# Softmax attention of a hybrid block: which operand of the value product is stationary, and where the probabilities are normalised

## The chip, the cores and the metric

The kernel runs on all 8 cores of one Trainium2 chip (two dies of four cores). A time is the device time of the slowest core for one launch, in microseconds (us). Each core computes 256 of the 2048 rows of the sequence; no core talks to another.

## The reference, cut to what matters

One layer: a norm, one input projection, two groups of heads side by side (sliding-window softmax attention with sinks, and a gated linear attention, GLA), an output projection, and a gated FFN. The change lies in the softmax attention.

```python
def swa_sink_attention(q, k, v, sinks, valid):
    ...
    s = jnp.einsum('bnqhgd,bnkhd->bnhgqk', qb, keys).astype(jnp.float32) * scale
    s = jnp.where(mask[None, :, None, None, None, :], s, NEG_INF)
    sink = sinks.astype(jnp.float32).reshape(SWA_KV_HEADS, SWA_GROUP)[None, None, :, :, None]
    m = jnp.maximum(jnp.max(s, axis=-1), sink)
    p = jnp.exp(s - m[..., None])
    denom = jnp.sum(p, axis=-1) + jnp.exp(sink - m)
    p = p / denom[..., None]
    o = jnp.einsum('bnhgqk,bnkhd->bnqhgd', p.astype(vals.dtype), vals)
...
mix = jnp.concatenate([swa_out.astype(hn.dtype), gla_out], axis=-1) @ w_out[l]
```

There are 8 query heads of 64 and 2 key/value heads; a chunk of 64 queries sees its own chunk of keys (64), and 80 others (the chunk before and 16 meta tokens).

## The kernel before, in words

Everything is float32. Large products are made from split operands: ScalarE rounds an operand to a high part (`..._hi`), VectorE subtracts to get the low part (`..._lo`), and TensorE runs three passes (L331 to L333). Small products of attention and GLA are plain float32 products; the profile shows each of them as two records. A float32 transpose is one record.

The order on every engine is written out by hand in `build`: one list of calls per engine, tied by semaphores. Each engine works its list in order, so an instruction that waits holds up all that stand behind it. The weights come in units of 128x1024 through three `stage` tiles (SyncE), ScalarE and VectorE split them, and the split tiles go round a ring whose slots TensorE frees.

The stage that the change touches first lies at about 57 to 88 us. Attention is worked in four slots s = 0 to 3: a slot is one of the core's two tiles of 128 rows (s // 2) and four of the eight heads (s % 2). For each slot:

- TensorE `scores(s)` (L696) makes the scores of the four heads; VectorE `row_max(s)` (L703, L708, L711) the negated maximum; ScalarE `exps(s)` (L716, L720) the exponentials `probs` with their row sums.
- TensorE `prob_transposes(s)` (L733, L735) turns the eight blocks of `probs` into one PSUM bank for the own keys (B_PTOWN) and one for the 80 others (B_PTPREV); ScalarE `own_probs` (L742) and VectorE `prev_probs` (L749) copy them out as `pt_own` and `pt_prev`.
- TensorE `weighted_values(s)` (L764, L766) multiplies with `values`, into the bank B_PTOWN again; VectorE `attention_out(s)` (L772, L774, L780) makes sum and reciprocal, and copies the result out, scaled, to `mix_swa`. The next slot's transposes wait for this copy (`swa_out`), since they write the same bank.

Between these stand, on TensorE, the key projections of further tiles for GLA (`key_proj`, two halves per tile, from `wkg_hi`), and on VectorE the work for them: `key_out` (L488, L492), `split_xt_lo` (L410), `split_x` (L435, L439), `rank_rest` (L529), `log_decay` (L559).

Later, at about 203 us, `mix_transposes(0)` and `(1)` (L1013) turn the eight 128x128 blocks of `mix_swa` into two banks; `mix_split_hi` and `mix_split_lo` (L1018, L1023) split them for the output projection (`out_unit`). `mix_transposes(2)` and `(3)` do the same for the GLA half.

## Time and profile before

| | us |
|---|---|
| median of 3 timed runs | 423.1 |
| lowest, highest | 422.45, 424.31 |
| span of the profiled execution, slowest core (core 0) | 425.1 |
| spans of its other cores | 416.1 to 423.5 |
| attention stage, from the first transposes to the decay sums | 57.28 to 87.16 |
| transposes of `mix_swa` | 202.72 to 203.6 |

The execution that was profiled has no timed figure of its own; its span, 2.0 us above the median of the timed runs, stands for it. All rows and stage times are those of core 0 in that execution, in us from the start of its span. The end of a TensorE record is modelled and lies behind the start of its follower; the step from one start to the next is what a record costs.

### The profile page before, as it was taken

What the parts mean: (1) busy time and instruction counts of PE and PEld (TensorE: products, weight loads), DVE (VectorE), ACT (ScalarE), POOL (GpSimd) and SP (SyncE); (2) the same over time, 40 slices, a digit from 0 to 9 for tenths busy, and PEclk for the clock granted to TensorE, in tenths of its full rate; (3) what the DMA queues carried; (4) which work ended last, traced back from release to release, by engine and by line L of the source; (5) the groups of instructions that cost most, each with busy time, mean ns of one, the idle gap of its engine ahead of it and who ended that gap; (6) DMA issues with size and microseconds to landing.
All of it is one profiled execution on the core that took longest, in us unless ns stands there. A gap on an engine that the chain in (4) does not pass through costs nothing.

```text
span 425.1 us, 5959 instructions; the slowest of 8 cores (416.1 to 425.1 us)
## 1 busy us (share of the span) xinstructions
PE 406.2 (96%) x2299; PEld 343.4 (81%) x2299; DVE 253.4 (60%) x368; ACT 222.5 (52%) x347; POOL 25.2 (6%) x48
## 2 busy tenths in 40 slices
PE   5987899999989999999999999999999999999993
PEld 2876888889979988878888888888888888888982
DVE  3554668667867875565886757446445445545515
ACT  3565356667587763665545455434434433534403
POOL 0010001002111220020010000000000000000001
PEclk8899799999999999999999999999999999999998
DMA  6997902426545624042545677556555566555302
GB/s 149 283 299 178 338 10 100 150 100 197 146 152 200 195 75 176 16 166 81 164 124 186 167 240 223 173 195 202 176 187 191 187 198 194 161 199 194 94 0 99
DMA packets 20906, 69.77 MB, mean 164 GB/s; under 512 B 2704, under 2 KB 2960, under 8 KB 20880
## 3 DMA queue, kind: packets, MB, share of 16 engines
q1 hardware_dynamic: 20880, 69.41, 52.0%
q8 instruction: 18, 0.29, 0.3%
q14 instruction: 8, 0.07, 0.0%
HBM read 68.35 MB, written 1.05 MB: 163 GB/s over the span
## 4 chain that ended last, share of the span: by engine, by line
PE 84%; DMA 9%; DVE 2%; ACT 2%; issue 1%; SPq 0%; POOLq 0%; POOL 0%; DVEq 0%; ACTq 0%
PE bank L331 25%; PE bank L333 24%; PE bank L332 24%; DMA stage<-in_w 7%; DMA x_in<-in_x 1%; PE bank L1148 1%; PE bank L766 1%; DVE w_lo L325 1%; PE bank L764 1%; ACT w_hi L310 1%; PE bank L609 1%; PE bank L627 1%; PE bank L696 1%; PE bank L538 0%; PE bank L1095 0%
## 5 line engine op out<-in xcount | busy, mean ns | idle before, releaser
L323 DVE TENSOR_TENSOR w_lo<-stage,w_hi 128x1024 fp32r<-128x1024 f32 x48 | 58.8, 1224 | 49.5 <-ACT w_hi L308 49.3
L308 ACT ACTIVATE w_hi<-stage 128x1024 fp32r<-128x1024 f32 x48 | 51.0, 1062 | 62.6 <-PE bank L333 53.7
L331 PE MATMUL bank<-w_hi,xo_lo 128*128 128x512 f32 (+1 forms) x192 | 72.9, 380 | 4.5 <-DVE w_lo L325 4.5
L333 PE MATMUL bank<-w_hi,xo_hi 128*128 128x512 f32 (+1 forms) x192 | 71.6, 373 | 0.0
L332 PE MATMUL bank<-w_lo,xo_hi 128*128 128x512 f32 (+1 forms) x192 | 71.5, 372 | 0.0
L323 DVE TENSOR_TENSOR wkg_lo<-stage,wkg_hi 128x1024 fp32r<-128x1024 f32 x26 | 32.7, 1256 | 30.1 <-ACT wkg_hi L308 30.1
L331 PEld LDWEIGHTS bank<-w_hi,xo_lo 128*128 128x128 f32 x192 | 36.8, 192 | 12.5 <-issue 4.2
L333 PEld LDWEIGHTS bank<-w_hi,xo_hi 128*128 128x128 f32 x192 | 36.8, 191 | 6.4
L332 PEld LDWEIGHTS bank<-w_lo,xo_hi 128*128 128x128 f32 x192 | 36.9, 192 | 6.0
L308 ACT ACTIVATE wkg_hi<-stage 128x1024 fp32r<-128x1024 f32 x26 | 27.6, 1060 | 26.7 <-PE bank L333 24.0
L331 PE MATMUL bank<-wkg_hi,xo_lo 128*128 128x512 f32 (+1 forms) x96 | 36.7, 382 | 4.4 <-ACT q_sb L809 4.4
L331 PE MATMUL bank<-wkg_hi,xt_lo 128*128 128x272 f32 (+1 forms) x128 | 39.2, 306 | 0.0
L332 PE MATMUL bank<-wkg_lo,xt_hi 128*128 128x272 f32 (+1 forms) x128 | 38.6, 302 | 0.0
L333 PE MATMUL bank<-wkg_hi,xt_hi 128*128 128x272 f32 (+1 forms) x128 | 38.6, 302 | 0.0
L333 PE MATMUL bank<-wkg_hi,xo_hi 128*128 128x512 f32 (+1 forms) x96 | 35.9, 374 | 0.0
L332 PE MATMUL bank<-wkg_lo,xo_hi 128*128 128x512 f32 (+1 forms) x96 | 35.9, 374 | 0.0
L331 PE MATMUL bank<-w_hi,xt_lo 128*128 128x512 f32 (+1 forms) x88 | 32.7, 372 | 0.0
L333 PE MATMUL bank<-w_hi,xt_hi 128*128 128x512 f32 (+1 forms) x88 | 32.6, 370 | 0.0
L332 PE MATMUL bank<-w_lo,xt_hi 128*128 128x512 f32 (+1 forms) x88 | 32.5, 370 | 0.0
L325 DVE SCALAR_TENSOR_TENSOR w_lo<-stage,n,w_hi 128x512 fp32r<-128x512 f32 x32 | 22.6, 749 | 15.2 <-ACT w_hi L310 15.0
L310 ACT ACTIVATE w_hi<-stage,n 128x512 fp32r<-128x512 f32 x32 | 21.4, 715 | 9.8 <-DMA stage<-in_w 8.7
L331 PEld LDWEIGHTS bank<-wkg_hi,xt_lo 128*128 128x128 f32 x128 | 24.1, 188 | 1.6 <-issue 0.6
(202 smaller groups left out, 740.1 us busy)
## 6 DMA issues: line engine op xcount, KB each, us to landing
stage<-in_w SPq DMA_DIRECT2D x87, 512.0 KB, 4.5
x_in<-in_x SPq DMA_DIRECT2D x16, 512.0 KB, 4.3
xt_in<-in_xt SPq DMA_DIRECT2D x15, 512.0 KB, 4.9
stage<-in_w SPq DMA_DIRECT2D x6, 256.0 KB, 8.0
xt_in<-in_xt SPq DMA_DIRECT2D x4, 256.0 KB, 7.3
x_own<-in_x SPq DMA_DIRECT2D x2, 512.0 KB, 9.4
out<-x_own SPq DMA_DIRECT2D x4, 256.0 KB, 2.4
stage<-in_w SPq DMA_DIRECT2D x2, 408.0 KB, 6.1
```

What stands on the lines that cost most here:

```text
L308: ins = nc.scalar.activation(hi, stage[n % STAGE][:, c], ACT.Copy)
L310: ins = nc.scalar.activation(hi, stage[n % STAGE][:, c], ACT.Copy, scale=n1[:, k:k + 1])
L323: ins = nc.vector.tensor_tensor(lo, stage[n % STAGE][:, c], hi.bitcast(F32), ALU.subtract)
L325: ins = nc.vector.scalar_tensor_tensor(out=lo, in0=stage[n % STAGE][:, c], scalar=n1[:, k:k + 1], in1=hi.bitcast(F32), op0=ALU.mult, op1=A ...
L331: nc.tensor.matmul(o, a_l, b_h, start=first, stop=False)
L332: nc.tensor.matmul(o, a_h, b_l, start=False, stop=False)
L333: return nc.tensor.matmul(o, a_h, b_h, start=False, stop=last)
L609: nc.tensor.matmul(bank[:, B_DECAY, :], later, la[:], start=g == 0 and i == 0, stop=False, skip_group_check=True)
L627: nc.tensor.matmul(bank[:, B_DECAY, :], rest, la[:], start=False, stop=False, skip_group_check=True)
L696: ins = nc.tensor.matmul(o, q_sb[r, 2 * hs_ + j, c * CH:(c + 1) * CH], windows[r, c * PREV:c * PREV + WIN], start=c != 0, stop=True)
L764: ins = nc.tensor.matmul(o, pt_own[:, head, q], values[0:CH, c + 1, v], start=False, stop=True)
L766: nc.tensor.matmul(o, pt_prev[:, head, q], values[:, c, v], start=True, stop=False)
```

## The change

- The value product swaps its operands. Before, a 64-column block of `pt_own` or `pt_prev` is stationary and 64 columns of `values` move; the result has the queries on the partitions. Now `values` of one key/value head is stationary, and the transposed probabilities of that head's two query heads (2 x 64 columns) move; the result has the head dimensions on the partitions. Per slot: 16 products with 64 moving columns become 8 with 128. The four with 80 rows come first, then the four with 64 rows.
- The division moves ahead of the transposes. `normalize(s)` makes sum and reciprocal on VectorE and multiplies `probs` (128x576) in place; `prob_transposes` waits for it (`norm_ready`) and no longer for `exp_done`.
- `attention_out` becomes a plain copy of 128x256, into `mix_swa` laid out as the output projection reads it. `mix_transposes` for the softmax half go away; `mix_split_hi` and `mix_split_lo` read `mix_swa` in SBUF. The host reorders the rows of `w_out` to match.
- On TensorE `scores(s + 1)` now stands ahead of `prob_transposes(s)`. On VectorE `row_max(s + 1)` stands ahead of `prev_probs(s)`, and `key_out(3)` ahead of `normalize(1)`.

```diff
         def prob_transposes(pe, s):
-            pe.wait_ge(exp_done, s + 1)
+            pe.wait_ge(norm_ready, s + 1)
...
-            for head in range(4):
-                v = slice((head // 2) * DH, (head // 2 + 1) * DH)
-                for own in range(2):
-                    for i in range(2):
-                        c = 2 * (s // 2) + i
-                        q = slice(i * CH, (i + 1) * CH)
-                        o = bank[q, B_PTOWN, head * DH:(head + 1) * DH]
+            for own in range(2):
+                for i in range(2):
+                    c = 2 * (s // 2) + i
+                    q = slice(i * CH, (i + 1) * CH)
+                    for g in range(2):
+                        d, heads = slice(g * DH, (g + 1) * DH), slice(2 * g, 2 * g + 2)
+                        o = bank[d, B_PTOWN, 0:2 * P].rearrange("p (j q) -> p j q", j=2)[:, :, q]
                         if own:
-                            ins = nc.tensor.matmul(o, pt_own[:, head, q], values[0:CH, c + 1, v], start=False, stop=True)
+                            ins = nc.tensor.matmul(o, values[0:CH, c + 1, d], pt_own[:, heads, q], start=False, stop=True,
+                                                   skip_group_check=True)
                         else:
-                            nc.tensor.matmul(o, pt_prev[:, head, q], values[:, c, v], start=True, stop=False)
+                            nc.tensor.matmul(o, values[:, c, d], pt_prev[:, heads, q], start=i == 0, stop=False,
+                                             skip_group_check=True)
...
+        def normalize(dve, s):
+            r = s % 2
             dve.wait_ge(exp_done, s + 1)
...
+            nc.vector.tensor_tensor(probs[:], probs[:], rden[:, r, :].unsqueeze(2).to_broadcast([P, 4, WIN]),
+                                    ALU.mult).then_inc(norm_ready, 1)
...
-            o = mix_swa[:, t, :].rearrange("p (g s j d) -> p g s j d", g=2, s=2, j=2)[:, :, r, :, :]
-            nc.vector.tensor_tensor(o, bank[:, B_PTOWN, 0:4 * DH].rearrange("p (g j d) -> p g j d", g=2, j=2),
-                                    rden[:, r, :].rearrange("p (g j) -> p g j", g=2).unsqueeze(3)
-                                    .to_broadcast([P, 2, 2, DH]), ALU.mult).then_inc(swa_out, 1)
+            o = mix_swa.rearrange("p (k t q) -> p k t q", k=4, t=OWN)[:, 2 * hs_:2 * hs_ + 2, t, :]
+            nc.vector.tensor_copy(o, bank[:, B_PTOWN, 0:2 * P].rearrange("p (j q) -> p j q", j=2)).then_inc(swa_out, 1)
...
+        def mix_source(i):
+
+            return mix_swa[:, i * HALF:(i + 1) * HALF] if i < 2 else bank[:, B_MIX[i - 2], :]
...
                 for s in range(4):
-                    prob_transposes(pe, s)
                     if s < 3:
                         scores(pe, s + 1)
+                    prob_transposes(pe, s)
                     key_proj(pe, EDGE + 1 + s, 0)
...
-                mix_transposes(pe, 0)
-                mix_transposes(pe, 1)
...
+    w_out = np.concatenate([w_out[h * DH:(h + 1) * DH] for j in range(4) for h in (j, 4 + j)] + [w_out[HALF:]])
```

TensorE in slot 1, after the first half of the key projection, at `weighted_values(1)`; each printed product is two records in the profile. Before:

```order
L766 MATMUL bank<-values,pt_prev 64x64 x2
L764 MATMUL bank<-values,pt_own 64x64 x2
L766 MATMUL bank<-values,pt_prev 64x64 x2
L764 MATMUL bank<-values,pt_own 64x64 x2
L766 MATMUL bank<-values,pt_prev 64x64 x2
```

Now:

```order
L767 MATMUL bank<-pt_prev,values 64x2x64 x4
L764 MATMUL bank<-pt_own,values 64x2x64 x4
```

Eight pieces that alternate have become two.

VectorE from the product that follows the first `rank_rest` to `split_x(0)`, slots 0 and 1. L529 and L410 are for the key projections, L749 is `prev_probs`, L703 to L711 `row_max`. Before:

```order
L529 TENSOR_TENSOR rank_t<-bank,rank_t 16x256
L410 TENSOR_TENSOR xt_lo<-xt_in,xt_hi 128x1024
L749 COPY pt_prev<-bank 80x512
L703 TENSOR_REDUCE smax<-bank 128x4
L708 SCALAR_TENSOR_TENSOR nmax<-smax,nsink 128x4
L711 TENSOR_TENSOR esink_in<-nmax,nsink 128x4
L772 TENSOR_TENSOR denom<-rowsum,esink 128x4
L774 RECIPROCAL rden<-denom 128x4
L780 TENSOR_TENSOR q_tok<-bank,rden 128x2x128
L488 TENSOR_SCALAR kk<-bank,rstd 128x256
L492 TENSOR_SCALAR glr<-bank,rstd 128x3x16
L435 CAST x_hi<-x_in 128x1024
```

Now, from the end of `row_max(1)`:

```order
L749 COPY pt_prev<-bank 80x512
L488 TENSOR_SCALAR kk<-bank,rstd 128x256
L492 TENSOR_SCALAR glr<-bank,rstd 128x3x16
L774 TENSOR_TENSOR denom<-rowsum,esink 128x4
L776 RECIPROCAL rden<-denom 128x4
L778 TENSOR_TENSOR probs<-probs,rden 128x576
L788 COPY q_tok<-bank 128x2x128
L435 CAST x_hi<-x_in 128x1024
```

The key output L488, L492 has moved ahead of sum and reciprocal, and the multiply of `probs` stands between these and the copy.

VectorE again, slots 2 and 3, now: `own_kdecs` (L585) and then to `prev_probs(3)`.

```order
L585 TENSOR_TENSOR gk_own<-gk_own,gb 128x512
L410 TENSOR_TENSOR xt_lo<-xt_in,xt_hi 128x1024
L529 TENSOR_TENSOR rank_t<-bank,rank_t 16x256
L774 TENSOR_TENSOR denom<-rowsum,esink 128x4
L776 RECIPROCAL rden<-denom 128x4
L778 TENSOR_TENSOR probs<-probs,rden 128x576
L788 COPY q_tok<-bank 128x2x128
L488 TENSOR_SCALAR kk<-bank,rstd 128x256
L492 TENSOR_SCALAR glr<-bank,rstd 128x3x16
L749 COPY pt_prev<-bank 80x512
```

Sum and reciprocal stood at the same place before, for the scaled copy of slot 2; now they are those of slot 3, and the transposes of slot 3 stand behind the multiply and the copy.

## Rows read from the trace of the kernel before

**Rows 1.** The page, parts 1 and 4: TensorE's busy time, and shares of the chain.

```profile
PE 406.2 (96%) x2299; PEld 343.4 (81%) x2299; DVE 253.4 (60%) x368; ACT 222.5 (52%) x347; POOL 25.2 (6%) x48
...
PE 84%; DMA 9%; DVE 2%; ACT 2%; issue 1%; SPq 0%; POOLq 0%; POOL 0%; DVEq 0%; ACTq 0%
```

**Rows 2.** Stages: length, busy of PE, PEld, DVE, ACT, POOL, clock, DMA, GB/s.

```profile
57.00:92.00 35.00, 34.88 (x363) 30.22 (x363) 25.99 (x52) 21.62 (x55) 2.45 (x6) 1.00 0.24 78
...
108.00:121.00 13.00, 11.64 (x74) 10.25 (x73) 9.53 (x15) 8.07 (x13) 2.35 (x4) 1.00 0.71 202
```

**Rows 3.** Groups by line, whole span: busy us, mean ns of one, idle before.

```profile
L766 PE MATMUL bank<-values,pt_prev 80*64 80x64 f32 x64 | 5.4, 246 | 0.1
...
L645 DVE TENSOR_TENSOR kk<-kk,gb 128x512 f32<-128x512 f32 x7 | 4.8, 692 | 6.3 <-ACT gb L621 6.3
...
L774 DVE RECIPROCAL rden<-denom 128x4 f32<-128x4 f32 x4 | 0.7, 178 | 0.1
...
L772 DVE TENSOR_TENSOR denom<-rowsum,esink 128x4 f32<-128x4 f32 x4 | 0.6, 157 | 0.0
```

**Rows 4.** TensorE in order of time, slot 0: start, length, line, records.

```profile
57.28 0.60 PE L733 MATMUL bank<-cst,probs 128*64 128x128 f32 x4
...
58.98 0.39 PE L331 MATMUL bank<-wkg_hi,xt_lo 128*128 128x272 f32 x1
...
60.47 0.29 PE L333 MATMUL bank<-wkg_hi,xt_hi 128*128 128x272 f32 x1
...
60.88 0.34 PE L766 MATMUL bank<-values,pt_prev 80*64 80x64 f32 x4
61.15 0.33 PE L764 MATMUL bank<-values,pt_own 64*64 64x64 f32 x4
...
62.99 0.39 PE L331 MATMUL bank<-wkg_hi,xt_lo 128*128 128x272 f32 x1
```

**Rows 5.** Line L764: ns min/median/max of loads and products; weight loads of one group.

```profile
L764 PEld LDWEIGHTS bank<-values,pt_own x64: 129/130/133, 61.1 to 87.0; 64*64 64x64 f32 x64
L764 PE MATMUL bank<-values,pt_own x64: 218/242/267, 61.1 to 87.0; 64*64 64x64 f32 x64
...
61.15 0.19 PEld L764 LDWEIGHTS bank<-values,pt_own 64*64 64x64 f32 x4
```

**Rows 6.** VectorE in order of time, slots 0 and 1.

```profile
57.66 0.26 DVE L492 TENSOR_SCALAR glr<-bank,rstd 128x48 f32<-128x48 f32 x1
...
60.09 0.69 DVE L749 COPY pt_prev<-bank 80x512 f32<-80x512 f32 x1
60.70 0.74 DVE L703 TENSOR_REDUCE smax<-bank 128x4 f32<-128x576 f32 x1
...
63.16 0.42 DVE L780 TENSOR_TENSOR q_tok<-bank,rden 128x256 f32<-128x256 f32 x1 [1.04 <-PE bank L764]
...
66.10 1.23 DVE L439 TENSOR_TENSOR x_lo<-x_in,x_hi 128x1024 fp32r<-128x1024 f32 x1
```

**Rows 7.** ScalarE in order of time, slot 3: first and last of the exponentials.

```profile
76.60 0.20 ACT L716 ACTIVATE esink<-esink_in 128x4 f32<-128x4 f32 x1
...
78.03 0.21 ACT L720 ACTIVATION_READ_ACCUMULATOR probs<-bank,nmax 128x1 f32 x1
```

**Rows 8.** TensorE around the transposes of the mixed output and the chunk updates.

```profile
202.72 1.03 PE L1013 MATMUL bank<-cst,q_tok 128*128 128x128 f32 x8
...
203.71 0.28 PE L332 MATMUL bank<-w_lo,xt_hi 128*128 128x256 f32 x1
```

**Rows 9.** Chain of waits in order of time: start, length, what.

```profile
72.04 0.86 PE bank L569 x2
...
108.65 0.71 DVE x_hi L435
...
110.68 6.21 DMA x_in<-in_x
...
205.19 1.08 PE bank L913 x32
```

More of the change, by code:

```diff
@@ L205, in build @@
         B_U, B_READ = 4, (6, 4)
-        B_MIX = (2, 3, 6, 7)
+        B_MIX = (6, 7)
         B_OUT, B_UP, B_GATE = 0, 4, 6
@@ L236, in build @@
         pt_ready, pt_own_out, pt_prev_out = sem("pt_ready"), sem("pt_own_out"), sem("pt_prev_out")
-        pv_ready, denom_ready, swa_out = sem("pv_ready"), sem("denom_ready"), sem("swa_out")
+        pv_ready, denom_ready, norm_ready, swa_out = sem("pv_ready"), sem("denom_ready"), sem("norm_ready"), sem("swa_out")
         a_out_act, a_out_dve, at_ready = sem("a_out_act"), sem("a_out_dve"), sem("at_ready")
@@ L775, in attention_out @@
             dve.wait_ge(denom_ready, 2 * s + 2)
+            nc.vector.tensor_tensor(probs[:], probs[:], rden[:, r, :].unsqueeze(2).to_broadcast([P, 4, WIN]),
+                                    ALU.mult).then_inc(norm_ready, 1)
+        def attention_out(dve, s):
+            t, hs_ = divmod(s, 2)
             dve.wait_ge(pv_ready, s + 1)
@@ L1000, in mix_at, with mix_transposes @@
             return k * OWN * P + t * P if k < 4 else 2 * HALF + t * HALF + (k - 4) * P
-        def mix_transposes(pe, i):
-            if i == 0:
-                pe.wait_ge(at_lo_ready, 4)
-            elif i >= 2:
-                pe.wait_ge(gla_out, i - 1)
-                pe.wait_ge(o_out_act, i - 1)
-                pe.wait_ge(o_out_dve, i - 1)
-            for k, t in [(2 * i + k, t) for k in range(2) for t in range(OWN)] if i < 2 else [(k, i - 2) for k in range(4, KT)]:
-                o = mix_at(k, t) - i * HALF
-                src = mix_swa if k < 4 else gv_sb
-                ins = nc.tensor.transpose(bank[:, B_MIX[i], o:o + P], src[:, t, (k % 4) * P:(k % 4 + 1) * P], ident)
+        def mix_transposes(pe, t):
+            pe.wait_ge(gla_out, t + 1)
+            pe.wait_ge(o_out_act, t + 1)
+            pe.wait_ge(o_out_dve, t + 1)
+            for k in range(4):
+                ins = nc.tensor.transpose(bank[:, B_MIX[t], k * P:(k + 1) * P], gv_sb[:, t, k * P:(k + 1) * P], ident)
             ins.then_inc(mt_ready, 1)
+        def mix_source(i):
+            return mix_swa[:, i * HALF:(i + 1) * HALF] if i < 2 else bank[:, B_MIX[i - 2], :]
         def mix_split_hi(act, i):
-            act.wait_ge(mt_ready, i + 1)
-            nc.scalar.activation(mix_hi[:, i * HALF:(i + 1) * HALF], bank[:, B_MIX[i], :], ACT.Copy).then_inc(mt_hi, 1)
+            if i < 2:
+                act.wait_ge(swa_out, 4)
+            else:
+                act.wait_ge(mt_ready, i - 1)
+            nc.scalar.activation(mix_hi[:, i * HALF:(i + 1) * HALF], mix_source(i), ACT.Copy).then_inc(mt_hi, 1)
         def mix_split_lo(dve, i):
@@ L1022, in mix_split_lo @@
             dve.wait_ge(mt_hi, i + 1)
-            nc.vector.tensor_tensor(mix_lo[:, c], bank[:, B_MIX[i], :], mix_hi[:, c].bitcast(F32), ALU.subtract).then_inc(mt_lo, 1)
+            nc.vector.tensor_tensor(mix_lo[:, c], mix_source(i), mix_hi[:, c].bitcast(F32), ALU.subtract).then_inc(mt_lo, 1)
         def out_unit(pe, i, t):
@@ L1255, in _ @@
                     if n == N_FFN + 4:
-                        sp.wait_ge(mt_ready, 2)
+                        sp.wait_ge(mt_lo, 2)
                         sp.dma_start(fwb, fw).then_inc(fw_in, 16)
@@ L1393, in _ @@
                         if i == 3:
-                            mix_transposes(pe, 2 + t)
+                            mix_transposes(pe, t)
                     ins.then_inc(unit_used, 1)
@@ L1648, in _ @@
                 key_out(dve, EDGE)
+                normalize(dve, 0)
                 rank_rest(dve, 0)
                 split_xt_lo(dve, 4)
+                row_max(dve, 1)
                 prev_probs(dve, 0)
-                row_max(dve, 1)
+                key_out(dve, 3)
+                normalize(dve, 1)
                 attention_out(dve, 0)
-                key_out(dve, 3)
                 split_x(dve, 0)
+                row_max(dve, 2)
                 prev_probs(dve, 1)
-                row_max(dve, 2)
                 log_decay(dve, 0)
                 split_xt_lo(dve, 5)
+                normalize(dve, 2)
                 attention_out(dve, 1)
@@ L1662, in _ @@
                 split_x(dve, 1)
+                row_max(dve, 3)
                 prev_probs(dve, 2)
-                row_max(dve, 3)
                 own_kdecs(dve)
@@ L1667, in _ @@
                 rank_rest(dve, 1)
+                normalize(dve, 3)
                 attention_out(dve, 2)
```

6 lines of the change are left out of this document (1 added, 5 removed).

## The prediction, before the kernel was run

> **What bounds the kernel now.** The page comes first. TensorE is busy for 96% of the span and holds 84% of the chain that ended last [rows 1]: whatever is added to or taken from its queue moves the end, unless a wait elsewhere absorbs it. The table by stage comes second. From 57 to 92 us, where attention runs between the key projections, TensorE idles for 0.12 us in 35 and its granted clock is 1.00, the 2.4 GHz level; from 108 to 121 us it idles for 1.36 us and the clock is still 1.00 [rows 2]. So in attention TensorE is full while VectorE, busy for 26 of 35 us, is followed closely. The change takes work off TensorE and puts VectorE work ahead of it, so the question is what lies between each exponential and the transposes that need it.
>
> **Value products: shorter.** Each slot s issues 32 records (16 products of two), in 8 groups of four that alternate between 80-row and 64-row stationaries. The groups start 0.265 us apart and a slot takes 62.99 - 60.88 = 2.11 us [rows 4]. Inside a group the four weight loads start within 0.19 - 0.13 = 0.06 us, and the last product starts 0.33 - 0.22 = 0.11 us after the first [rows 4, 5]: two pairs, one on each half of the output partitions, and each pair side by side. I read 0.265 as one load (0.055), two pairs of 0.053, and 0.105 until the next group may start. The 0.053 is a 64-column record at the rate of the long product: the own-decay product holds the chain for 0.86 us with two records of 512 columns [rows 9], or 0.107 per 128.
> The TensorEngine Tiling page of the Trainium skill (Key Properties) says that a change of tiling mode drains the engine; the trace agrees, with those 0.105 us at each change.
> Afterwards a slot has two groups, four products with 80 rows and then four with 64. Each has 8 records of 128 columns, again on two halves of the output, so four rounds: 0.055 + 4 x 0.107 + 0.105 = 0.586 us, and 1.17 us a slot. Saved: 0.94 a slot, 3.8 us in four. The form itself (64-column stationary, 128 moving columns) is not unknown: the chunk updates run 32 such records in 1.08 us [rows 9], while 32 x 0.107 one behind the other would be 3.4. They also use both row halves, so four tiles at once, 8 rounds of 0.109. The value products use one row position at a time and get two. Bounds: four at a time would give 0.54 a slot, 2.5 us less in all; one at a time 16 x 0.107 + 0.3 = 2.0, 3.4 us more. I take two at a time, as the groups of before show it.
>
> **Transposes of the mixed output: removed.** The eight L1013 transposes start at 202.72; the product behind them would have been 0.12 apart from its follower at 203.71, so they cost 0.87 us [rows 8]. They stand in the unbroken TensorE chain. The splits that read their banks now read SBUF 0.9 us earlier, and nothing else waits there: **-0.87 us**. VectorE's state updates, which come after, wait for the chunk updates, and move forward with them.
>
> **Normalising first: new waits.** Each slot gets a VectorE multiply over 128x576 ahead of its transposes. A 128x512 product of SBUF operands takes 0.692 us [rows 3]; at its 1.04 ns per column beyond a fixed 0.16, 576 take 0.76. With sum (0.157), reciprocal (0.178) and two gaps of 0.03 the normalisation is 1.15 us. The scaled copy L780 (0.42) becomes a plain copy of the same size, at no difference. I now walk the queues, taking 0.05 to 0.07 us for a semaphore, 1.62 us for half a key projection behind small tiles (58.98 to 60.60) and 1.50 (twelve steps of 0.125) behind large ones, 0.88 for eight transposes, and 1.04 for a row maximum with its two short followers [rows 3, 4, 6].
> - *Slot 0, transposes.* The exponentials end at 57.0, but VectorE is in the key output until 57.92 [rows 6]; it then normalises until 59.00. TensorE does the scores of slot 1 first, from 57.28: between the transposes and 58.98 they took 0.82 before [rows 4], so it is free at 58.10. It waits until 59.07: **0.97**.
> - *Slot 0, values.* VectorE has rank_rest (0.34), the xt split (1.15), row maximum (1.04) and the copy pt_prev (0.61 to 0.69) behind the normalisation, and is done at 62.14. TensorE is ready at 61.6: **0.60**. Before, the wait there was 0.18 (60.60 to 60.88, less the 0.10 at a change of tile sizes).
> - *Slot 1, transposes.* The normalisation now stands behind key_out(3), which needs the key projection that TensorE has just ended (65.00). From there: 0.20 to start, 0.66 for the two outputs, 1.08 to normalise, 0.34 for the copy that frees the bank (the transposes wait for `swa_out` too), so 67.35. TensorE covers it with logits and scores until 65.98: **1.37**.
> - *Slot 1, values.* After 67.28 VectorE has split_x (1.86, its second part is [rows 6]), row maximum and pt_prev: 70.79. TensorE is there at 69.89: **0.97**.
> - *Slot 2.* The exponentials, now behind own_probs(1), gates and a split on ScalarE, end at 73.36, the bank is free at 74.9; TensorE is busy until 76.18 with own_decays and scores: no wait. Values: pt_prev ends at 79.01 behind split_x, TensorE waits from 78.87: **0.20**.
> - *Slot 3, transposes.* ScalarE starts exps(3) at 79.30, needs 1.64 [rows 7], then rank_copy (0.29), and VectorE rank_rest (0.42), the normalisation and the copy: 83.29. TensorE is through with logits at 82.11: **1.18**. There is no scores stage here to cover any of it. Values: no wait.
>
> New waits 5.29, less 0.18 of before, is +5.1; with the 3.76 saved the stage ends **+1.35 us** later. The queues that these steps pass: VectorE delays split_x(0) and split_x(1) by 1.8 and 2.7 us and with them two x_in loads of SyncE, but ScalarE reads those tiles later as well, after exps(2) and at about 87 us, when they have landed. ScalarE's exps and own_probs are in line with the new times above.
> The lag is not absorbed later. The next idle stretch hangs on an x_in load issued at 110.68, whose buffer VectorE frees after a split that itself waited 0.5 us for TensorE [rows 9]: it moves with TensorE. The loads of SyncE run behind splits that wait for TensorE's ring slots.
>
> **Sum.** +1.35 - 0.87 = +0.48. The profiled execution spans 425.1 us (core 0), the timed runs have a median of 423.1, so 2.0 less; 425.6 in the profile is **423.6 us** in a run.
>
> **Rivals.** About 0.5% (2.1 us) is what a measurement of this kernel can tell from no change.
> (a) *The value products don't pair.* Both halves of the output take the same bank in alternation, now with 128 columns; if every record streams alone, a slot takes 2.0 us and nothing is saved, so the waits stand alone: 423.6 + 3.4 = 427.0, slower. It decides from 1.57 us a slot. Against it: the pairs of the groups of before [rows 4, 5]. Chance 0.12.
> (b) *Weight loads are open.* If a load can't run under a product of the same rows, each further round costs 0.055 more, 6 rounds a slot, 1.3 us in all: 424.9. The chunk updates speak against it: 8 rounds of 0.107 with loads of 0.055 would take 1.3 us where they took 1.08 [rows 9]. Chance 0.13.
> TensorE: Matmul & The Clock Gate, Part 3, of the Trainium skill says that a load overlaps running products only when the row group differs; that rule would give (b).
> (c) *The waits are shorter or covered.* If VectorE gets to the normalisations earlier than I walk (a shorter multiply, key_out(3) sooner), or if the idle stretch at 118 us swallows the lag, only the savings count: -0.87 for a swallowed lag, 422.2; with two of the big waits gone, some 421. Speaks against: VectorE's order is fixed, and the split before that stretch waits for TensorE. Chance 0.17.
> (d) *More waits of the same kind.* The walk errs at six places by 0.1 to 0.3 each, and VectorE's later tiles (xt splits) could come late too: +1.5, 425.1. Chance 0.13.
>
> The forecast itself has 0.45. The range takes (b), (c) and (d) in and most of the way to (a): **421.6 to 426.6 us**. Chances: faster by over 0.5% 0.07, within 0.5% 0.74, slower by over 0.5% 0.19 (all of (a), half of (d)).
>
> **What would show it.** Value groups L767 and L764 of 0.59 us each, eight records, twice a slot: right; 1.0 us each with single records 0.107 apart: (a); 0.75: (b). TensorE idle of about 1 us before the transposes of slots 0, 1 and 3 and before the values of slots 0 and 1, released by VectorE's multiply, copy and pt_prev; none before those of slot 2. The decay sums L609 at 88.5 instead of 87.16, and no L1013-like block at 202 to 204. If attention ends no later than before, the walk of VectorE's queue is wrong; if TensorE's clock falls below 1.00 in the new waits, a cost is there that I set at nothing.

## The result, and the profile of the changed kernel

The changed kernel takes 426.2 us (median of 9 runs), the kernel before 423.5 beside it: the ratio is 1.0056, 95% interval 1.0039 to 1.0073. A second measurement, with 11 more runs (`e5_after_again` below), gives 1.0047 (1.0030 to 1.0064). Both together: some **2.2 us slower**, where the forecast was 0.5 us. That lies within the range given, near its upper end, but not for all the reasons given. One of the nine runs, 444.5 us, fell in the slower state that some executions of any kernel show, with a lower granted clock on one die; the ratio leaves it out.

The profiled execution spans 423.6 us (core 2) in a timed run of 425.6. The page, parts 1 and 4, as in [rows 1]:

```profile
PE 402.8 (95%) x2227; PEld 341.8 (81%) x2227; DVE 255.7 (60%) x372; ACT 222.8 (53%) x347; POOL 27.5 (6%) x48
...
PE 81%; DMA 8%; DVE 4%; ACT 2%; issue 2%; SPq 1%; POOLq 0%; POOL 0%; DVEq 0%; ACTq 0%
```

TensorE is busy 3.4 us less, and yet the end is no earlier: its share of the chain fell from 84 to 81%, and VectorE's rose from 2 to 4%. The span itself (423.6 against 425.1) misleads here, since the cores of one execution reach attention at times up to 8 us apart. So all that follows is read by stage, between two landmarks on TensorE, as the median of the eight cores. The window by stage, over the attention stage of core 2 (columns as in [rows 2]):

```profile
56.00:91.00 35.00, 29.62 (x288) 25.71 (x287) 27.51 (x55) 21.87 (x57) 2.22 (x6) 1.00 0.21 76
```

TensorE idled for 0.12 us in 35 before [rows 2], now for 5.38. The clock is still 1.00. TensorE in order of time shows where, and how long the value products take ([rows 4] answers to it; in brackets the idle time and what ended it):

```profile
58.36 0.63 PE L733 MATMUL bank<-cst,probs 128*64 128x128 f32 x4 [0.87 <-DVE probs L778]
...
61.90 0.66 PE L767 MATMUL bank<-pt_prev,values 80*64 80x128 f32 x8 [0.96 <-issue]
62.48 0.65 PE L764 MATMUL bank<-pt_own,values 64*64 64x128 f32 x8
...
67.05 0.60 PE L733 MATMUL bank<-cst,probs 128*64 128x128 f32 x4 [1.32 <-DVE probs L778]
...
70.62 0.66 PE L767 MATMUL bank<-pt_prev,values 80*64 80x128 f32 x8 [1.03 <-DVE pt_prev L749]
71.21 0.65 PE L764 MATMUL bank<-pt_own,values 64*64 64x128 f32 x8
...
78.78 0.66 PE L767 MATMUL bank<-pt_prev,values 80*64 80x128 f32 x8 [0.20 <-DVE pt_prev L749]
...
82.97 0.60 PE L733 MATMUL bank<-cst,probs 128*64 128x128 f32 x4 [1.00 <-DVE probs L778]
```

Two groups a slot, 0.58 to 0.59 us apart, as forecast, and six waits, whose sum is 5.38 us. VectorE in order of time, slot 0 and the first step of slot 1 (as in [rows 6]):

```profile
57.15 0.15 DVE L774 TENSOR_TENSOR denom<-rowsum,esink 128x4 f32<-128x4 f32 x1
57.34 0.18 DVE L776 RECIPROCAL rden<-denom 128x4 f32<-128x4 f32 x1
57.55 0.76 DVE L778 TENSOR_TENSOR probs<-probs,rden 128x576 f32<-128x576 f32 x1
58.34 0.42 DVE L529 TENSOR_TENSOR rank_t<-bank,rank_t 16x256 fp32r<-16x256 f32 x1
58.79 1.23 DVE L410 TENSOR_TENSOR xt_lo<-xt_in,xt_hi 128x1024 fp32r<-128x1024 f32 x1
60.05 0.76 DVE L703 TENSOR_REDUCE smax<-bank 128x4 f32<-128x576 f32 x1
60.84 0.16 DVE L708 SCALAR_TENSOR_TENSOR nmax<-smax,nsink 128x4 f32<-128x4 f32 x1
61.03 0.16 DVE L711 TENSOR_TENSOR esink_in<-nmax,nsink 128x4 f32<-128x4 f32 x1
61.11 0.68 DVE L749 COPY pt_prev<-bank 80x512 f32<-80x512 f32 x1
64.88 0.48 DVE L488 TENSOR_SCALAR kk<-bank,rstd 128x256 f32<-128x256 f32 x1 [3.09 <-PE bank L333]
```

The multiply takes 0.76 us, the figure that the prediction worked out. From it to pt_prev nothing is idle: the queue is full, and pt_prev ends at 61.79 us, with which the values may start. The trace names "issue" as what ended that wait; the semaphore of pt_prev is what the values wait for, and it comes 0.1 us before they start. Behind pt_prev VectorE stands idle for 3.09 us, until the key projection ends.

**By stage**, medians of eight cores in us. "Attention" runs from the rank transpose L517 to the first decay sums L609, "groups" from there to the transposes ahead of the sums, "mixing" from those to the chunk updates (the part with L1013). From the chunk updates to the end of the span the median is 219.8 to 220.0 us in every kernel below.

| kernel | attention | groups | mixing | ratio to before (95%) |
|---|---|---|---|---|
| before | 30.10 | 103.57 | 12.58 | 1 |
| changed | 31.76 | 104.21 | 11.74 | 1.0056 (1.0039-1.0073) |
| e5_after_again | 31.77 | 104.08 | 11.74 | 1.0047 (1.0030-1.0064) |
| e1_grouped | 26.58 | 103.19 | 12.58 | 0.9919 (0.9899-0.9939) |
| e2_reordered | 27.16 | 104.21 | 11.74 | 0.9945 (0.9925-0.9965) |
| e3_no_multiply | 29.52 | 104.30 | 11.74 | 0.9998 (0.9983-1.0014) |
| e4_padded | 31.76 | 103.12 | 11.72 | 1.0016 (0.9997-1.0035) |
| e6_reordered_padded | 27.17 | 103.22 | 11.72 | 0.9905 (0.9884-0.9926) |
| e7_no_transposes | 30.10 | 103.10 | 11.72 | 0.9969 (0.9953-0.9984) |
| e8_two_swaps | 30.46 | 104.30 | 11.73 | 1.0033 (1.0014-1.0052) |
| e9_before_padded | 30.10 | 103.56 | 12.59 | 1.0018 (1.0002-1.0035) |
| e10_i_outer | 33.43 | 104.51 | 11.74 | 1.0115 (1.0085-1.0146) |
| e11_unpaired | 31.81 | 104.50 | 11.74 | 1.0040 (1.0019-1.0061) |
| e12_best | 26.56 | 103.91 | 11.72 | 0.9914 (0.9885-0.9943) |

Against the kernel before, the changed one has +1.66 in attention and -0.84 in the mixing: +0.8 us, where I forecast +0.48. The other part stands in the groups, which I had at nothing: +0.5 and +0.6 us between the two profiles of the changed kernel and the one of the kernel before, and some 0.9 between the medians of the programs that lie like one or the other (103.1 to 103.6 against 104.1 to 104.5). Together 1.3 to 1.7 us of the 2.2 measured. The rest is about as large as the intervals, but it has one sign: in eleven of the thirteen rows the measured ratio lies 0.1 to 1.4 us above what the three stages add up to, in four of them by more than the interval. That part is not explained. The stretch ahead of attention can't be compared, as the cores differ there by more.

### The profile page after: what moved, and what is told of

It reads as the page before. It is cut to its first block, busy times and chain, and to the rows that moved or that the text cites. A ratio compares the mean times of both kernels' runs of the same rounds, so it can differ in the third digit from the quotient of the medians.

```text
span 423.6 us, 5816 instructions; the slowest of 8 cores (418.6 to 423.6 us)
## 1 busy us (share of the span) xinstructions
PE 402.8 (95%) x2227; PEld 341.8 (81%) x2227; DVE 255.7 (60%) x372; ACT 222.8 (53%) x347; POOL 27.5 (6%) x48
## 4 chain that ended last, share of the span: by engine, by line
PE 81%; DMA 8%; DVE 4%; ACT 2%; issue 2%; SPq 1%; POOLq 0%; POOL 0%; DVEq 0%; ACTq 0%
PE bank L331 25%; PE bank L333 24%; PE bank L332 24%; DMA stage<-in_w 7%; DMA x_in<-in_x 1%; PE bank L1154 1%; DVE w_lo L325 1%; SPq L1232 1%; PE bank L609 1%; ACT w_hi L310 1%; PE bank L627 1%; DVE x_lo L439 1%; PE bank L767 0%; PE bank L1101 0%; PE bank L733 0%
## 5 line engine op out<-in xcount | busy, mean ns | idle before, releaser
L332 PE MATMUL bank<-w_lo,xo_hi 128*128 128x512 f32 (+1 forms) x192 | 72.4, 377 | 0.0
```

Of the source, the lines that this page charges most:

```text
L332: nc.tensor.matmul(o, a_h, b_l, start=False, stop=False)
```

## The experiments

My theory after reading the trace: the saving on the value products comes from fewer changes of tile size, not from the new orientation; the multiply and its place in VectorE's queue give it back as waits; and the groups lose time to something that the attention code only shifts.

**1. The order of the products alone** (`e1_grouped`, on the kernel before; the last product of a head is passed `skip_group_check=True` as well):

```diff
-            for head in range(4):
-                v = slice((head // 2) * DH, (head // 2 + 1) * DH)
-                for own in range(2):
+            for own in range(2):
+                for head in range(4):
+                    v = slice((head // 2) * DH, (head // 2 + 1) * DH)
...
-                            nc.tensor.matmul(o, pt_prev[:, head, q], values[:, c, v], start=True, stop=False)
+                            nc.tensor.matmul(o, pt_prev[:, head, q], values[:, c, v], start=head == 0, stop=False,
+                                             skip_group_check=True)
```

> The kernel before, with the value products alone put in another order: per slot all eight products with 80-row probabilities first, then all eight with 64-row ones, so two groups of 16 records of 64 columns in place of eight groups of four; stationary and moving operands, the normalisation after the products and the transposes L1013 all stay. Theory (what is saved is the 0.105 us at each change between 80 and 64 rows, not the new orientation): six changes a slot less, 0.63 us, and six first loads of 0.055, 0.33 us, so a slot takes about 1.2 us where it took 2.11, and the attention stage from the rank transpose to the decay sums is 3.7 us shorter than its 30.10, less what TensorE then waits for VectorE and ScalarE: between 26.5 and 28.5; the whole 419.5 to 422. Rival (128 moving columns are what saves): 64-column records behind open loads keep a slot near 2.1 us, and the time stays that of before.

The time falls by 0.81%, 3.4 us. TensorE in order of time, slot 0 of this kernel:

```profile
59.32 0.69 PE L767 MATMUL bank<-values,pt_prev 80*64 80x64 f32 x16
59.93 0.68 PE L764 MATMUL bank<-values,pt_own 64*64 64x64 f32 x16
60.55 0.39 PE L331 MATMUL bank<-wkg_hi,xt_lo 128*128 128x272 f32 x1
```

A slot takes 60.55 - 59.32 = 1.23 us with the old orientation (2.11 before, 1.17 with the new one). 16 products of 64 columns move as many columns as 8 of 128, so the orientation is worth 0.06 us a slot; the six tile changes with their first loads are worth 0.88. There are no new waits, as nothing is added ahead of the transposes. The rival fell. By the TensorEngine Tiling page of the Trainium skill (Key Properties) a change of tiling mode drains the engine; the trace agrees, with 0.88 us for six changes, or 0.15 each.

Grouping also moves each own product away from the product whose sum it adds to, which no run separates. The trace of the kernel before speaks against that cause (core 0, the rows behind those of [rows 4]):

```profile
61.15 0.33 PE L764 MATMUL bank<-values,pt_own 64*64 64x64 f32 x4
61.41 0.34 PE L766 MATMUL bank<-values,pt_prev 80*64 80x64 f32 x4
61.68 0.33 PE L764 MATMUL bank<-values,pt_own 64*64 64x64 f32 x4
```

The step from 64 to 80 rows, where the next head starts a new sum, takes 0.26 us, and the step from 80 to 64 rows, which adds to the sum just written, 0.27.

**2. The order on VectorE and ScalarE** (`e2_reordered`, on the changed kernel). VectorE's part:

```diff
-                key_out(dve, EDGE)
                 normalize(dve, 0)
-                rank_rest(dve, 0)
-                split_xt_lo(dve, 4)
                 row_max(dve, 1)
                 prev_probs(dve, 0)
-                key_out(dve, 3)
+                key_out(dve, EDGE)
+                rank_rest(dve, 0)
+                split_xt_lo(dve, 4)
                 normalize(dve, 1)
                 attention_out(dve, 0)
-                split_x(dve, 0)
+                key_out(dve, 3)
                 row_max(dve, 2)
                 prev_probs(dve, 1)
+                split_x(dve, 0)
```

Slots 2 and 3 are treated in the same way. On ScalarE one split of xt moves behind exps(2), the other behind exps(3) and the second rank copy; gates(0) now stands ahead of own_probs(1).

> The changed kernel with VectorE's and ScalarE's attention steps in another order, nothing else: the normalisation, the row maximum and pt_prev stand ahead of key_out, rank_rest and the splits, and on ScalarE own_probs(1) and the exponentials stand ahead of the splits. Theory (the new waits are a matter of what stands ahead of the multiply on VectorE, not of the multiply's 0.76 us itself): all six waits, 5.4 us in all, fall below 0.3 each, the stage ends after 26.5 to 28 us where the changed kernel takes 31.76, and the whole is about 4 to 5 us under the changed kernel, 420 to 422. Rival (the chain scores, exponentials, sum, reciprocal, multiply is itself longer than what TensorE has to do between): the transposes of slots 0 and 3 still wait 0.7 to 1.0 us, 2 us are won at most, and 424 stays. A second rival: steps that were moved back come late (key_out, splits of xt) and TensorE waits for them instead; then new waits show before the key projections or the rank transposes.

The stage takes 27.16 us, 4.60 less than in the changed kernel, and the ratio fell from 1.0056 to 0.9945. Of the six waits none is left; two small ones came in at the steps that were moved back (TensorE in order of time, core 5):

```profile
75.90 0.50 PE L538 MATMUL bank<-w,rank_t 96*128 96x256 f32 x2 [0.27 <-DVE rank_t L529]
...
77.61 0.39 PE L331 MATMUL bank<-wkg_hi,xt_lo 128*128 128x272 f32 x1 [0.18 <-DVE xt_lo L410]
```

So TensorE had enough to do to cover the multiply; the waits came from what stood beside it in the queues. The run changes VectorE's and ScalarE's order together and does not tell their shares apart. The first rival fell, the second holds for 0.45 us.

**3. Without the multiply** (`e3_no_multiply`). The softmax half of the mixed output is then not normalised.

```diff
-            dve.wait_ge(denom_ready, 2 * s + 1)
-            nc.vector.reciprocal(rden[:, r, :], denom[:, r, :]).then_inc(denom_ready, 1)
-            dve.wait_ge(denom_ready, 2 * s + 2)
-            nc.vector.tensor_tensor(probs[:], probs[:], rden[:, r, :].unsqueeze(2).to_broadcast([P, 4, WIN]),
-                                    ALU.mult).then_inc(norm_ready, 1)
+            dve.wait_ge(denom_ready, s + 1)
+            nc.vector.reciprocal(rden[:, r, :], denom[:, r, :]).then_inc(norm_ready, 1)
```

> The changed kernel without the multiply of the probabilities by the reciprocal (the softmax half of the mixed output is then not normalised); the transposes wait for the reciprocal instead. Theory (each of the three waits before the transposes of slots 0, 1 and 3 ends with the multiply, 0.76 us long, and the two value waits hang on VectorE's queue behind it): the transposes wait 0.1, 0.5 and 0.2 us in place of 0.87, 1.32 and 1.00, the values no longer than now; the stage takes 29.0 to 29.5 in place of 31.76, and the whole is 2.3 to 2.8 us under the changed kernel. Rival (the waits come from the exponentials, ScalarE's side, or from key_out): the waits shrink by less than 0.3 each and the time by less than 1.

Measured: 29.52 in the stage, 2.24 less; ratio 0.9998 against 1.0056. The waits before the transposes of slots 0, 1 and 3 are none, 0.51 and 0.40 us in place of 0.87, 1.32 and 1.00 (the last had been expected at 0.2):

```profile
60.78 0.66 PE L767 MATMUL bank<-pt_prev,values 80*64 80x128 f32 x8 [1.11 <-issue]
65.13 0.60 PE L733 MATMUL bank<-cst,probs 128*64 128x128 f32 x4 [0.51 <-DVE rden L776]
68.70 0.66 PE L767 MATMUL bank<-pt_prev,values 80*64 80x128 f32 x8 [1.02 <-DVE pt_prev L749]
80.26 0.60 PE L733 MATMUL bank<-cst,probs 128*64 128x128 f32 x4 [0.40 <-issue]
```

But the wait before the values of slot 0 grew from 0.96 to 1.11, where I expected no growth: TensorE arrives earlier than pt_prev does. Even with a multiply that costs nothing, four waits remain, 3.04 us in all, two before the values and two before the transposes.

**4. Two swaps** (`e8_two_swaps`, on the changed kernel) separate the two kinds of wait:

```diff
-                key_out(dve, EDGE)
                 normalize(dve, 0)
+                key_out(dve, EDGE)
...
-                key_out(dve, 3)
                 normalize(dve, 1)
+                key_out(dve, 3)
```

> The changed kernel with two swaps on VectorE: the normalisation of slot 0 ahead of key_out(EDGE), that of slot 1 ahead of key_out(3). Theory (VectorE's queue is full up to pt_prev of slot 0, idle behind it): in slot 0 the transposes no longer wait (0.87 gone), but pt_prev ends when it did, so the wait before the values grows from 0.96 to 1.8 and nothing is won; in slot 1 the multiply moves into the 3.1 us in which VectorE idles, the transposes wait 0.2 (for the bank) in place of 1.32, and the values 0.95 in place of 1.03. The stage takes 30.6 in place of 31.76, the whole 1.1 us less. Rival (each wait belongs to its own multiply and goes with it): 0.87 and 1.32 both go, the stage takes 29.6.

Measured: 30.46, 1.3 us less (the rival had 2.2). TensorE in order of time, core 1:

```profile
60.27 0.66 PE L767 MATMUL bank<-pt_prev,values 80*64 80x128 f32 x8 [1.54 <-issue]
64.35 0.60 PE L733 MATMUL bank<-cst,probs 128*64 128x128 f32 x4 [0.24 <-issue]
67.92 0.66 PE L767 MATMUL bank<-pt_prev,values 80*64 80x128 f32 x8 [1.03 <-DVE pt_prev L749]
```

Slot 0: 0.87 + 0.96 = 1.83 became 0 + 1.54 (1.8 was expected), since the order inside a full stretch of the queue changes little. Slot 1: 1.32 became 0.24, since the multiply moved into the 3.09 us in which VectorE had stood idle. The whole time fell less than the stage: 1.0033 beside the changed kernel's 1.0047, some 0.6 us where 1.1 was expected, with intervals of 0.8 us to each side.

**5. The value products in other groupings** (`e10_i_outer` and `e11_unpaired`, on the changed kernel):

```diff
-            for own in range(2):
-                for i in range(2):
+            for i in range(2):
+                for own in range(2):
```

> The changed kernel with the value products of a slot in four groups (80 rows, 64, 80, 64) in place of two, the two output halves still in turn. Theory (0.055 for a first load, 0.107 for each pair of 128 columns, 0.105 at each change): a group takes 0.055 + 2 x 0.107 + 0.105 = 0.374, a slot 1.50 in place of 1.17. Slot 3's products have nothing after them that waits, so they cost all of it; in the other slots the waits behind them take up a part: the stage ends 0.3 to 1.3 us later than 31.76. Rival (a change costs nothing with 128 moving columns): 1.17 a slot, stage as it is.

```diff
-                for i in range(2):
-                    c = 2 * (s // 2) + i
-                    q = slice(i * CH, (i + 1) * CH)
-                    for g in range(2):
+                for g in range(2):
+                    for i in range(2):
+                        c = 2 * (s // 2) + i
+                        q = slice(i * CH, (i + 1) * CH)
```

> The changed kernel with the value products of one output half in a row, then those of the other (still 80 rows first, then 64): what stands next to each other no longer goes to different halves, except once in the middle. Theory (two products run side by side only if neighbours go to different halves): of the four products of a group, each of two records of 128 columns, the first two and the last two share a half and run one behind the other; with some overlap in the middle a group takes 0.055 + 6 to 8 x 0.107 + 0.105 = 0.80 to 1.02 in place of 0.585, a slot 1.6 to 2.0, and the stage ends 0.4 to 3 us later. Rival (the two halves run side by side whatever the order): 1.17 a slot.

TensorE in order of time, first of `e10_i_outer`, then of `e11_unpaired`, both core 0:

```profile
55.43 0.44 PE L767 MATMUL bank<-pt_prev,values 80*64 80x128 f32 x4 [0.96 <-issue]
55.80 0.44 PE L764 MATMUL bank<-pt_own,values 64*64 64x128 f32 x4
56.16 0.44 PE L767 MATMUL bank<-pt_prev,values 80*64 80x128 f32 x4
56.53 0.44 PE L764 MATMUL bank<-pt_own,values 64*64 64x128 f32 x4
```

```profile
61.92 0.66 PE L767 MATMUL bank<-pt_prev,values 80*64 80x128 f32 x8 [0.96 <-issue]
62.52 0.66 PE L764 MATMUL bank<-pt_own,values 64*64 64x128 f32 x8
63.11 0.39 PE L331 MATMUL bank<-wkg_hi,xt_lo 128*128 128x272 f32 x1
```

Four groups start 0.37 us apart: the sum 0.055 + 2 x 0.107 + 0.105 = 0.374 holds, and so a tile change and its first load cost 0.15 to 0.16 us with 128 moving columns too. The other theory fell: with the halves no longer in turn a group still takes 0.60 us. The records still start in pairs, 0.11 us from pair to pair. Two at a time was right as a rate; that neighbours must go to different halves was not. Whether the two records of one product run side by side, or products are taken ahead of their turn, is open.

`e10_i_outer` is slower than its groups explain: the stage is 32.65 on four cores (+0.9, within the expectation) and 34.2 to 35.2 on the other four, and by the ratios the time is 2.5 to 2.9 us over the changed kernel. Windows of 4 us (columns as in [rows 2]; the clock is third from the end), core 0 and then core 1, where the stage takes 32.66:

```profile
54.00:58.00 4.00, 3.04 (x26) 2.17 (x25) 1.26 (x4) 2.69 (x11) 0.37 (x2) 0.92 0.00 1
58.00:62.00 4.00, 3.22 (x28) 2.74 (x27) 2.26 (x7) 0.00 (x0) 0.37 (x1) 0.65 0.00 0
62.00:66.00 4.00, 2.97 (x28) 2.59 (x26) 3.81 (x7) 3.02 (x5) 0.00 (x0) 1.00 0.31 87
66.00:70.00 4.00, 4.00 (x25) 3.06 (x22) 3.25 (x8) 2.84 (x12) 0.74 (x2) 0.70 0.45 179
```

```profile
58.00:62.00 4.00, 3.04 (x30) 2.27 (x28) 2.44 (x5) 2.61 (x11) 0.00 (x0) 1.00 0.00 0
```

On core 0 the granted clock falls to the lower level (1.2 GHz) twice, after waits of 0.87 and 0.96 us, and of 0.78 and 1.03 us; the other three cores show one such fall each. In `e8_two_swaps` one core of eight did the same behind its wait of 1.54 us: 0.57 from 58 to 62 us, and a stage of 31.97 in place of 30.46. Neither profile of the changed kernel shows it in attention (16 cores, 31.75 to 31.77), nor does any kernel in which the waits are gone.

**6. The groups.** In the changed kernel the stretch from the decay sums of group 4 to those of group 5 (the "sixth group" of the expectations) takes 14.31 us, before 13.42. The chain of waits there (start, length, what), core 2:

```profile
136.55 0.71 DVE x_hi L435
...
137.28 1.24 DVE x_lo L439
...
138.57 5.18 DMA x_in<-in_x
...
143.78 0.03 ACT state L391
```

The load of x_in needs 4.6 to 5.7 us from issue to landing on the eight cores, the same one before 3.2 to 4.3. A packet of 16 KB on the queue "instruction", TensorE's next piece of code, starts 1.6 to 2.5 us ahead of the decay sums of group 4 on every core and takes 1.2 to 2.0 us, where most others take 0.9 to 1.3. Queues of core 2 from 137 to 140 us (packets, MB, share of the 16 DMA engines):

```profile
q1 hardware_dynamic: 166, 0.61, 65.9%
q8 instruction: 1, 0.02, 4.1%
```

The kernel before has its packet 7.2 to 8.0 us behind that mark: ahead of the mark its trace has 128 TensorE records more (64 of products, 64 of their loads). `e4_padded` moves the packet alone:

```diff
+                for _ in range(36):
+                    nc.tensor.matmul(bank[0:8, B_PROJ + 1, 0:8], glr[:, 0, 0:8], glr[:, 0, 0:8], start=True, stop=True)
```

> The changed kernel with 36 tiny TensorE matmuls more (8 by 8, results never read) in the idle time before the edge keys' projection, which shifts every later code-fetch packet of TensorE against its work by about the instructions that the change took out. In the changed kernel TensorE stands still in the sixth group of the gated-linear stage, 0.5 to 0.9 us on every core, where a load of x_in lands 5.2 to 5.5 us after its issue while a 16 KB packet of code falls on it; before, such stalls stood in groups 3 and 4. Theory (the packet delays the load): the sixth group's stall is gone or in another group, and the group stage takes some 0.6 us less or the same with its stall elsewhere. Rival (SyncE issues that load later because the splits ahead of it were moved): the stall stays in the sixth group with its size. In both the added products cost under 0.3 us.

The stall falls from 0.9 us to 0.1 (13.49; 13.4 on four cores, 13.6 on two, 14.0 on two), without one in its place: the groups take 103.12 in place of 104.21, ratio 1.0016 against 1.0056. SyncE issues the load at the same place as before, 3.42 us ahead of the mark, so the rival, a later issue, fell. The view of x_in of this kernel (core 1) has for the load of that place:

```profile
DMA to landing us min/median/max: 3.5/3.5/3.5
```

`e6_reordered_padded` joins it with experiment 2.

> The reordered kernel with the 36 tiny products of the padded one. Theory (order of VectorE and place of the code packets are two separate costs, which add): the attention stage stays at 27.16, the group stage takes 67.3 to 67.6 in place of the reordered kernel's 68.2, the whole is 0.5 to 1 us under the reordered kernel, 420.5 or so. Rival (the stall belongs to the x_in loads, which the reordering moved again): the sixth group keeps 14 us or more.

Both effects add: 27.17 and 103.22, the sixth group at 13.40 to 13.44 on every core, ratio 0.9905. (The "group stage" of the expectation is the first five groups: 67.5 us here, 68.5 in the reordered kernel.) By the ratios this is 1.7 us under the reordered kernel, more than the 1 us of the stage, within the intervals. `e9_before_padded` puts the reverse to the test, on the kernel before: the same two lines with `range(28)`.

> The kernel before with 28 tiny products (8 by 8, never read) in the same idle time ahead of the edge keys' projection, everything else untouched. In the padded kernel 36 of them moved the 16 KB code packets from about 138 us (where they took 1.2 to 2.0 us, beside the load of x_in for the sixth group) to about 128 and 148 us, and the sixth group's stall went. In the kernel before they stand at 128 and 147 us; 28 products should bring one to about 137 us. Theory (the packet beside that load makes the stall, whatever attention looks like): the sixth group takes 14.0 to 14.9 us in place of 13.42, the group stage from the first decay sums to the sum transposes 104.1 in place of 103.1 to 103.6, the time grows by 0.5 to 1 us (ratio 1.001 to 1.003). Rival (the stall belongs to the changed kernel's later splits and loads): the sixth group stays at 13.4, and the time with it.

This missed: 13.49 in the sixth group and 103.56 in all. The packet did come to 136 to 141 us, but by TensorE's work it stands 0.6 to 1.1 us behind the decay sums, when the load of x_in has nearly landed (3.4 to 4.4 us). So the run doesn't test what it was meant to. That its ratio, 1.0018, lies in the forecast is luck: no stage of it is longer. Over all 14 profiles: where the packet starts 0.4 to 2.6 us ahead of that mark (seven profiles, all of programs as long as the changed one) the stretch takes 13.7 to 15.6 us on 53 of 56 cores and 13.4 to 13.5 on three; where it starts behind the mark (the other seven) it takes 13.4 to 14.0 on all 56. That the place of the packet counts is shown by `e4_padded`. That it works through the load of x_in can be read from the same profiles: on all 112 cores the load is issued 3.42 us ahead of the mark, and the stretch takes 13.4 us plus what the load needs beyond 4.15 us, within 0.23 us. With the packet ahead of the mark the load needs 4.1 to 6.4 us, median 5.0; in the other seven profiles 3.1 to 4.7, median 3.7. On two cores of `e4_padded` it needs 4.7 without the packet, so the packet is not the only thing that delays it. No run took the load away.

**7. The transposes alone** (`e7_no_transposes`, on the kernel before; half of the mixed output is then in the wrong layout):

```diff
-                mix_transposes(pe, 0)
-                mix_transposes(pe, 1)
```

> The kernel before without the eight transposes L1013 of the softmax half: its splits read the untransposed output straight from SBUF, as those of the changed kernel do, so half of the mixed output is in the wrong layout. Attention is as before. Theory: the stage from the sum transposes to the chunk updates falls from 12.58 by 0.85 us to 11.7 and all else stays, so the time falls by the same 0.85 (ratio 0.998). Rival (what is won there is lost at the output units, where splits or weight loads then end last): the stage behind it grows from 4.07 or 27.44, and nothing is won.

Measured: 11.72 in place of 12.58. The stages behind stay, 4.07 us to the state reads and 20.1 from there to the transposes of the second norm. The 0.86 us are a plain gain. The ratio, 0.9969, is lower than the 0.998 expected, as the groups take 103.10 in place of 103.57.

**8. The changed kernel again**, for a firmer ratio:

> The changed kernel once more, beside the others of this batch. By the stages of its first profile it is 0.8 us (attention plus the removed transposes) and about 0.6 us (the group stage) over the kernel before: a ratio of 1.003. The first measurement gave 1.0056; if that stands, 1 us more is lost where the medians by stage don't show it, at the start of the program.

1.0047: between the two figures of the expectation, and the groups are again at 104.1. Whether more is lost at the start of the program stays open.

**9. A version that beats both** (`e12_best`, on `e6_reordered_padded`):

```diff
-                own_kdecs(dve)
-                normalize(dve, 3)
                 rank_rest(dve, 1)
+                normalize(dve, 3)
                 attention_out(dve, 2)
                 split_xt_lo(dve, 6)
+                own_kdecs(dve)
...
+                dve.wait_ge(own_kdec, 1)
```

> The reordered and padded kernel with own_kdecs of VectorE behind the splits of slot 3 in place of ahead of its normalisation, and rank_rest(1) ahead of it. There the logits waited 0.26 us for rank_rest and a key projection 0.17 us for its split. Theory: both waits go, the stage takes 26.7 in place of 27.17, the whole about 0.4 us less than the reordered and padded kernel, 419.8; ratio to the kernel before 0.990. Rival (the transposes of slot 3 then wait for the copy that frees their bank): 0.3 stays and nothing is won. Against the grouped kernel (26.58 in the stage, but 0.85 more for the transposes L1013) it should be 0.7 us ahead.

The stage fell to 26.56, but the first of the groups then takes 13.73 in place of 13.50, and the time doesn't improve: 0.9914. Within their intervals `e12_best`, `e6_reordered_padded` and `e1_grouped` are alike, 0.8 to 1.0% under the kernel before. The 0.7 us by which it should lead the grouped kernel don't show.

## Why the prediction held, and where it did not

- *Value products 1.17 us a slot.* Right (61.90 to 63.07); rivals (a), one at a time, and (b), open loads, are out. `e10_i_outer` confirms the terms. TensorE: Matmul & The Clock Gate, Part 3, of the Trainium skill has a load overlap products only when the row group differs; here all loads use the same rows and pairs still follow each other 0.11 us apart, so the measurement decides against it for such small tiles (80 or 64 rows, 64 columns). The reason for two at a time (two halves in turn) is refuted by `e11_unpaired`. The bound for four at a time, 0.54 a slot, left out the two changes of 0.105; with them it is 0.75. It entered no other figure.
- *Transposes removed, -0.87.* Right: 0.84 in the changed kernel, 0.86 in `e7_no_transposes`.
- *Slot 0, transposes.* 0.97 forecast, 0.87 measured; slot 1 1.37 and 1.32; slot 3 1.18 and 1.00. Right in place, cause and nearly in size. The walk took 1.08 us for a normalisation, where the prediction had added up 1.15; it measures 1.16 (57.15 to 58.31).
- *Slot 0, values.* **0.60 forecast, 0.96 measured**, the term that was mis-sized. TensorE's side was right: I had it ready for the values 2.53 us after the transposes began, and it was after 2.58 (58.36 to 60.94). VectorE needs 3.48 us from the multiply's end (58.31) to pt_prev's (61.79), where I had 3.14 (59.00 to 62.14): rank_rest takes 0.45 for 0.34 and the split 1.26 for 1.15, by the distance of their starts, and the copy 0.68 for 0.61. The steps ran one behind the other with the full length of each, where I had let them overlap.
- *Slot 1 and 2, values.* 0.97 and 0.20; measured 1.03 and 0.20.
- *The stage, +1.35.* Measured +1.66. The waits' sum is 5.38 for 5.29, so 0.1 of it is theirs: slot 0's error is nearly offset by slots 0, 1 and 3 before the transposes, and that is luck. With the 3.76 saved and the 0.12 of before this gives +1.50. The other 0.16 us are in no wait: by the steps from start to start, the transposes of `probs` take 0.48 us less in all, and scores, own decays, logits and rank transposes 0.63 more, work that the change left alone but gave other neighbours on TensorE.
- *"The lag is not absorbed later", and nothing is added later.* The first half held; the second was the step that failed. The groups lose 0.5 to 0.9 us, and it lies in a load that lands later beside a code packet. I took the queues of SyncE and VectorE past the changed stage, but not TensorE's own code, which the change made shorter. It isn't what the change does to attention: `e4_padded` keeps attention as it is and has the 1.1 us back.
- *The rival (d), more waits of the same kind, 425.1,* comes nearest in time, for another reason. (c) is out: the waits are there in full, and `e3_no_multiply` shows that the lag passes to the end in full (2.24 in the stage, 0.58% or 2.5 us in the time).

By the forecast's sum, with the measured stage and groups in place of its own, the time would be 423.6 + 0.3 + 0.5 to 0.9 = 424.4 to 424.8; the two ratios have 425.1 to 425.5 (423.1 x 1.0047 to 1.0056), with intervals of 0.7 us to each side. So the forecast of 423.6 was 1.5 to 1.9 us low. The measured time still lies in the stated range because that is 5 us wide, and the ratio stands on the border between "within 0.5%" (chance 0.74) and "slower by over 0.5%" (0.19). Of the miss, 0.3 to 1.1 us has no cause shown here.

## What to carry to other kernels

Before changing an operand's orientation, count moving columns and changes of tile size apart: here the columns were the same, and grouping products of one size gave 3.4 us without any new work. A step put ahead of a busy engine's work costs what its queue makes of it, so look first for the stretch in which the helping engine stands idle and put the step there. And compare programs by stage, since a change of a hundred instructions moves the code packets of a later stage into or out of the way of its loads.

## What had not been expected of the hardware

- A code packet of 16 KB beside a 512 KB load of x_in: with the packet beside it the load takes 4.1 to 6.4 us on 56 cores (median 5.0), in place of 3.1 to 4.7 on 56 others (median 3.7), and the group of products that waits for it takes 0.6 to 1.2 us longer than 13.4 by the programs' medians. How the packet delays the load is open: no run tried it.
- Behind attention waits of about 1 us TensorE's granted clock fell on some cores: on none of 16 with the changed kernel, on one of 8 with `e8_two_swaps`, on four of 8 with `e10_i_outer`, at a cost of 1.5 to 2.6 us each. What decides between the cores is open.
- Value products run two at a time whatever half of the output their neighbours write.
